# An encoder step on eight cores: GpSimd leaves the bridge into attention, and VectorE joins the differential maps

**Trace summary.** How to read it: one execution, slowest core, us unless ns; L and a number is a source line. 1 busy time by engine, 2 the same in 40 slices (tenths; PEclk the granted TensorE clock), 3 DMA queues, 4 the chain that set the end, 5 groups by cost and what they waited for, 6 DMA issues and landing times.

```text
span 1192.5 us, 15754 instructions; the slowest of 8 cores (1182.4 to 1192.5 us)
## 1 busy us (share of the span) xinstructions
PE 1132.8 (95%) x6188; PEld 975.6 (82%) x6188; DVE 672.9 (56%) x980; ACT 425.3 (36%) x752; POOL 303.1 (25%) x207
## 2 busy tenths in 40 slices
PE   6889999999999999999999968989999999999996
PEld 5668888888888888888888746878999888889996
DVE  6766666666666666666666597666655443332202
ACT  6843333333333333333332355544544332220001
POOL 0132222222222222222222256512323321000001
PEclk9899999999999999999999999999999999999998
DMA  9311111221111111111122620321302110969840
GB/s 263 128 53 53 53 54 53 54 54 53 54 53 54 53 53 54 54 54 53 54 53 54 171 81 1 122 61 42 105 21 94 34 42 25 338 238 293 295 131 19
DMA packets 48393, 106.54 MB, mean 89 GB/s; under 512 B 5696, under 2 KB 18496, under 8 KB 48192
## 3 DMA queue, kind: packets, MB, share of 16 engines
q1 hardware_dynamic: 48320, 105.54, 28.6%
HBM read 103.39 MB, written 2.13 MB: 88 GB/s over the span
## 4 chain that ended last, share of the span: by engine, by line
PE 83%; DVE 8%; ACT 4%; DMA 3%; issue 2%; POOL 1%; SPq 0%; DVEq 0%; ACTq 0%
PE ps L847 18%; PE ps L848 17%; PE ps L849 17%; PE ps L1027 12%; PE ps L1187 7%; PE ps L1209 3%; PE ps L1055 2%; PE ps L1132 2%; DMA raw<-w_v 1%; PE ps L1167 1%; PE ps L998 1%; DVE x L1862 1%; PE ps L1134 1%; DVE resid L1856 1%; DVE sq L1845 1%
## 5 line engine op out<-in xcount | busy, mean ns | idle before, releaser
L847 PE MATMUL ps<-operands_a,op_hi 128*128 128x512 f32 x352 | 137.9, 392 | 11.4 <-DVE b L1820 11.4
L1791 DVE TENSOR_TENSOR op_lo<-op_sum,op_hi 128x512 fp32r<-128x512 f32 x118 | 90.8, 782 | 97.2 <-POOL op_sum L2389 96.0
L848 PE MATMUL ps<-operands_a,op_hi 128*128 128x512 f32 x352 | 137.4, 390 | 0.0
L849 PE MATMUL ps<-operands_a,op_lo 128*128 128x512 f32 x352 | 137.4, 390 | 0.0
L2395 POOL TENSOR_TENSOR hidden<-hidden,rstd 128x512 f32<-128x512 f32 x44 | 68.9, 1568 | 261.5 <-ACT hidden L1425 261.5
L847 PE MATMUL ps<-hidden_r,wdh 128*128 128x512 f32 x320 | 125.2, 391 | 3.2 <-DVE wdl L1826 3.2
L848 PE MATMUL ps<-hidden_r,wdh 128*128 128x512 f32 x320 | 125.2, 391 | 0.0
L849 PE MATMUL ps<-hidden_r,wdl 128*128 128x512 f32 x320 | 125.1, 391 | 0.0
L1923 DVE TENSOR_TENSOR y<-ps,y 128x1024 f32<-128x1024 f32 x72 | 87.7, 1219 | 53.8 <-PE ps L849 53.8
L1388 ACT ACTIVATE hidden<-ps 128x512 f32<-128x512 f32 x80 | 47.8, 598 | 162.4 <-PE ps L849 160.8
L1027 PE MATMUL ps<-x,wh 128*128 128x512 f32 (+1 forms) x320 | 97.3, 377 | 0.2 <-POOL wl L2419 0.2
(11 more groups left out here) (266 smaller groups left out, 2315.9 us busy)
## 6 DMA issues: line engine op xcount, KB each, us to landing
w<-wg SPq DMA_DIRECT2D x22, 512.0 KB, 5.7
w<-wu SPq DMA_DIRECT2D x22, 512.0 KB, 5.9
w<-wd SPq DMA_DIRECT2D x22, 512.0 KB, 5.0
wd_raw<-wd SPq DMA_DIRECT2D x80, 128.0 KB, 2.4
a_raw<-wg SPq DMA_DIRECT2D x22, 256.0 KB, 3.8
a_raw<-wu SPq DMA_DIRECT2D x22, 256.0 KB, 4.8
op_sum<-wg SPq DMA_DIRECT2D x20, 256.0 KB, 4.2
op_sum<-wu SPq DMA_DIRECT2D x20, 256.0 KB, 2.6
```

Of the source, the lines that this page charges most:

```text
L847: pe.matmul(out, wa, xa, start=start, stop=False, skip_group_check=True)
L848: pe.matmul(out, wa, xb, start=False, stop=False, skip_group_check=True)
L849: return pe.matmul(out, wb, xa, start=False, stop=stop, skip_group_check=True)
L1791: dve.tensor_tensor(op_lo[:, op_slot(op), :, :], op_fp32(c, op), op_hi[:, op_slot(op), :, :].bitcast(F32), ALU.subtract).then_inc(op_ready, 1)
```

**Timings so far.**

| what | value |
|---|---|
| median of 3 runs | 1195.1 us (1194.56 to 1197.41) |
| profiled execution | 1194.32 us, span of its slowest core 1192.5 us |
| spans of the eight cores | 1182.4 to 1192.5 us |
| TensorE (PE) busy | 1132.8 us, 95% |
| VectorE (DVE) busy | 672.9 us, 56% |
| ScalarE (ACT) busy | 425.3 us, 36% |
| GpSimd (POOL) busy | 303.1 us, 25% |

**Computes.**

```python
def diff_attention(q, k, v, q_pos, k_pos, lam):
    scale = DIFF_HEAD_DIM ** -0.5
    q1, q2 = q[..., :DIFF_HEAD_DIM], q[..., DIFF_HEAD_DIM:]
    k1, k2 = k[..., :DIFF_HEAD_DIM], k[..., DIFF_HEAD_DIM:]
    ...
    w = attn_map(q1, k1) - lam * attn_map(q2, k2)      # two softmax maps, with a bias by distance
    return jnp.einsum('bhqk,bkhd->bqhd', w, v.astype(jnp.float32))

def encoder_layer(x, past, ...):
    h = x + 0.5 * rms_norm(swiglu(rms_norm(x, ff1_pre_g), ff1_w_gate, ff1_w_up, ff1_w_down), ff1_post_g)
    mix, rows = token_mixer(rms_norm(h, mix_pre_g), past, w_in, ..., w_out, lam_init)
    h = h + rms_norm(mix, mix_post_g)
    h = h + 0.5 * rms_norm(swiglu(rms_norm(h, ff2_pre_g), ff2_w_gate, ff2_w_up, ff2_w_down), ff2_post_g)
    return rms_norm(h, final_g), rows
```

**Patch.** GpSimd no longer scales `y`, adds pairs of squares or splits three of the four first weight pieces between feed-forward and attention: VectorE does the scaling and these splits, and TensorE sums every square by itself (8 sums for a tile where there were 4, and 8 for the second tile's output squares where VectorE's adds had left 3). In the heads VectorE multiplies the second map by a factor and adds it to the first (`merged`), so that TensorE turns one map and the tail. The tail's rows are processed on all 128 partitions.

```diff
-DVE_MIX = [("V", 1, 0)]
+DVE_MIX = [("V", 0, 0), ("V", 0, 1), ("K", 0), ("V", 1, 0)]
...
+SQUARES_AFTER = {1: (0, 1), 2: (2, 3), 3: (4, 5), 4: (6,), 5: (7,)}
+DVE_BRIDGE = [("add", 0, d) for d in range(KC)] + [("add", 1, d) for d in range(3)]
+DVE_BRIDGE += [("split", 0, ("V", 0, 0)), ("split", 0, ("V", 0, 1)), ("resid", 0, 0)]
 for _k in range(KC):
     DVE_BRIDGE += [("add", 1, _k + 3)] * (_k + 3 < KC) + [("resid", 0, _k + 1)] * (_k + 1 < KC) + [("low", 0, _k)]
-DVE_BRIDGE += [("resid", 1, 0)]
+DVE_BRIDGE += [("split", 0, ("K", 0)), ("resid", 1, 0)]
...
-POOL_BRIDGE = [("scale", 1), ("scale", 2), ("scale", 3), ("scale", 4), ("pair", 1), ("scale", 5), ("scale", 6), ("pair", 3),
-               ("scale", 7), ("pair", 5), ("pair", 7)]
+ACT_BRIDGE = [("square", 0, k) for k in range(KC)] + [("split", 0, ("V", 0, 0)), ("split", 0, ("V", 0, 1)), ("root", 0, 0)]
+ACT_BRIDGE += [("square", 1, 0), ("square", 1, 1)]
 for _k in range(KC):
+    ACT_BRIDGE += [("high", 0, _k)]
+    ACT_BRIDGE += [("square", 1, j) for j in ((2, 3), (4, 5), (6,), (7,), (), (), (), ())[_k]]
+    if _k == 5:
+        ACT_BRIDGE += [("split", 0, ("K", 0))]
+ACT_BRIDGE += [("root", 1, 0)] + [("high", 1, k) for k in range(KC)] + [("split", 1, ("Q", 0))]
...
+            def late_square_sum(k):
+                pe.wait_ge(out_sq, KC + k + 1)
+                pe.matmul(ps[:, KC - 1, :], ones[:], late_square(k), start=k == 0, stop=k == KC - 1).then_inc(late_summed, 1)
...
                 for k in range(KC):        # first_values(h)
...
-                    if (h, k) == (0, SUMS_AFTER):
-                        out_square_sums(1)
-                    if k % 2:
-                        if (h, k) == (0, 1):
-                            pe.wait_ge(y_done, Y_DONE + KC + 5)
-                        pe.wait_ge(pair_ready, KC // 2 * h + k // 2 + 1)
-                        pe.matmul(psC[:, h, :], ones[:], tmp[:, k // 2 % 2, tile(h)], start=k == 1, stop=k == KC - 1).then_inc(sums, 1)
+                    if h == 0:
+                        for j in SQUARES_AFTER.get(k, ()):
+                            late_square_sum(j)
+                    if (h, k) == (0, 0):
+                        pe.wait_ge(y_done, Y_DONE + KC + 5)
+                    pe.wait_ge(sq_ready, KC * (h + 1) + k + 1)
+                    pe.matmul(psC[:, h, :], ones[:], sq[:, k % 2, tile(h)], start=k == 0, stop=k == KC - 1).then_inc(sums, 1)
...
-                    for m in range(2):     # turn(e, g)
-                        pe.matmul(DT[:, c0:c0 + P], maps[:, e % 2, m, kc], D[:, m, :], start=x == 0 and m == 0, stop=m == 1,
-                                  skip_group_check=True)
-                    last = pe.matmul(DT[:, c0 + P:c0 + MQ], maps[0:2 * TAIL, e % 2, 2, kc], D_tail[0:2 * TAIL, :],
-                                     start=False, stop=True, skip_group_check=True)
+                    pe.matmul(DT[:, c0:c0 + P], maps[:, e % 2, 0, kc], D[:], start=x == 0, stop=True, skip_group_check=True)
+                    last = pe.matmul(DT[:, c0 + P:c0 + MQ], maps[:, e % 2, 2, kc], D_tail[:], start=False, stop=True,
+                                     skip_group_check=True)
...
-                    if 2 <= k <= SUMMED:
+                    if t == 0 and 2 <= k <= SUMMED:
...
-                        dve.tensor_tensor(y[:, k, c], y[:, k, c], rstd[:, c], ALU.mult).then_inc(scaled_v, 1)
-                        dve.wait_ge(scaled_v, t + 1)
-                    else:
-                        dve.wait_ge(scaled_p, (KC - 1) * t + k)
+                    dve.tensor_tensor(y[:, k, c], y[:, k, c], rstd[:, c], ALU.mult).then_inc(scaled_v, 1)
+                    dve.wait_ge(scaled_v, KC * t + k + 1)
...
+            def merged(e):
+                dve.wait_ge(de_done, 3 * e + 2)
+                dve.reciprocal(rl[:, 0:2], ls[:, 0:2]).then_inc(coef_ready, 1)
+                dve.wait_ge(coef_ready, 4 * e + 1)
+                dve.scalar_tensor_tensor(coef[:, 1:2], rl[:, 1:2], signs[:, 1:2], ls[:, 0:1], ALU.mult, ALU.mult).then_inc(coef_ready, 1)
+                dve.wait_ge(coef_ready, 4 * e + 2)
+                dve.scalar_tensor_tensor(maps[:, e % 2, 0, :], maps[:, e % 2, 1, :], coef[:, 1:2], maps[:, e % 2, 0, :],
+                                         ALU.mult, ALU.add)
...
-            for g in range(3):
+            for g in range(2):
                 turned_lo(2, g)
                 biased(3, g)
+            turned_lo(2, 2)
+            merged(3)
+            biased(3, 2)
             head_out(2)
...
-            split_lo(("V", 0, 0))
-            split_lo(("V", 0, 1))
-            for t in range(NT):
...
-                split_lo((("K", 0), ("Q", 0))[t])
+            split_lo(("Q", 0))
```

More of the change, by code:

```diff
@@ L264, in last_bank @@
     return d - 4 if t and d >= KC - 2 else d
-SUMS_AFTER = KC // 2
-DVE_BRIDGE = [("add", 0, d) for d in range(KC)] + [("add", 1, d) for d in range(3)] + [("resid", 0, 0)]
+SQUARES_AFTER = {1: (0, 1), 2: (2, 3), 3: (4, 5), 4: (6,), 5: (7,)}
+DVE_BRIDGE = [("add", 0, d) for d in range(KC)] + [("add", 1, d) for d in range(3)]
+DVE_BRIDGE += [("split", 0, ("V", 0, 0)), ("split", 0, ("V", 0, 1)), ("resid", 0, 0)]
 for _k in range(KC):
     DVE_BRIDGE += [("add", 1, _k + 3)] * (_k + 3 < KC) + [("resid", 0, _k + 1)] * (_k + 1 < KC) + [("low", 0, _k)]
-DVE_BRIDGE += [("resid", 1, 0)]
+DVE_BRIDGE += [("split", 0, ("K", 0)), ("resid", 1, 0)]
 for _k in range(KC):
     DVE_BRIDGE += [("resid", 1, _k + 1)] * (_k + 1 < KC) + [("low", 1, _k)]
-ACT_BRIDGE = [("square", 0, k) for k in range(KC)] + [("square", 1, k) for k in range(3)] + [("root", 0, 0)]
+ACT_BRIDGE = [("square", 0, k) for k in range(KC)] + [("split", 0, ("V", 0, 0)), ("split", 0, ("V", 0, 1)), ("root", 0, 0)]
+ACT_BRIDGE += [("square", 1, 0), ("square", 1, 1)]
 for _k in range(KC):
-    ACT_BRIDGE += [("high", 0, _k)] + [("square", 1, _k + 3)] * (_k + 3 < KC)
-ACT_BRIDGE += [("root", 1, 0)] + [("high", 1, k) for k in range(KC)]
-POOL_BRIDGE = [("scale", 1), ("scale", 2), ("scale", 3), ("scale", 4), ("pair", 1), ("scale", 5), ("scale", 6), ("pair", 3),
-               ("scale", 7), ("pair", 5), ("pair", 7)]
+    ACT_BRIDGE += [("high", 0, _k)]
[3 more added lines that the diff above has]
+ACT_BRIDGE += [("root", 1, 0)] + [("high", 1, k) for k in range(KC)] + [("split", 1, ("Q", 0))]
 def build_program(nc):
@@ L348, in build_program @@
         tri = at("tri", [P, 3, P], F32R)
-        D = at("D", [P, 2, P], F32)
+        D = at("D", [P, P], F32)
         D_tail = at("D_tail", [P, TAIL], F32)
@@ L467, in build_program @@
             sem(n) for n in ("sq_ready", "sums", "ln_done", "rstd_ready", "xh_ready", "x_ready", "r_ready"))
-        pair_ready, out_sq, out_sum, out_sums, scaled_v, scaled_p, hq_ready, turned, row_done, row_ready = (
-            sem(n) for n in ("pair_ready", "out_sq", "out_sum", "out_sums", "scaled_v", "scaled_p", "hq_ready", "turned",
+        out_sq, out_sum, out_sums, late_summed, scaled_v, hq_ready, turned, row_done, row_ready = (
+            sem(n) for n in ("out_sq", "out_sum", "out_sums", "late_summed", "scaled_v", "hq_ready", "turned",
                              "row_done", "row_ready"))
@@ L533, in v_split, with late_square @@
             return vh[pair % 2][:, t, :], vl[pair % 2][:, t, :]
+        def late_square(k):
+            return (sq, tmp)[k // 2 % 2][:, k % 2, tile(1)]
         def add_past(engine, unit):
@@ L805, in _ @@
             sp.wait_ge(sq_ready, 3 * KC)
-            sp.wait_ge(sums, KC)
+            sp.wait_ge(sums, NT * KC)
             sp.wait_ge(hq_ready, 1)
@@ L973, in last_out, with out_square_sums @@
                     if d == 2:
[L974 to L985, removed]
+                        out_square_sums()
+            def out_square_sums():
+                bank = ps[:, KC - 2, :]
+                pe.wait_ge(y_done, Y_DONE + KC - 1)
+                pe.wait_ge(out_sum, SUMMED - 1)
+                pe.matmul(bank, ones[:], sq[:, 0, tile(0)], start=True, stop=False)
+                pe.wait_ge(out_sq, KC - 1)
+                pe.matmul(bank, ones[:], sq[:, 1, tile(0)], start=False, stop=False)
+                pe.wait_ge(out_sq, KC)
+                pe.matmul(bank, ones[:], tmp[:, 0, tile(0)], start=False, stop=True).then_inc(out_sums, 1)
+            def late_square_sum(k):
+                pe.wait_ge(out_sq, KC + k + 1)
+                pe.matmul(ps[:, KC - 1, :], ones[:], late_square(k), start=k == 0, stop=k == KC - 1).then_inc(late_summed, 1)
             def first_values(h):
                 if h == 0:
-                    pe.wait_ge(mix_ready, 2)
+                    pe.wait_ge(mix_ready_v, 2)
                     pe.wait_ge(y_done, Y_DONE + KC + 2)
@@ L1398, in bridge @@
                     act.wait_ge(y_done, Y_DONE + KC * t + k + 1)
-                    if 2 <= k < KC - 1:
-                        act.wait_ge(out_sum, (SUMMED - 1) * t + k - 1)
-                    out = tmp[:, 0, tile(t)] if k == KC - 1 else sq[:, min(k, 1), tile(t)]
+                    if t == 0:
```

(85 more changed lines are left out.)

**Predicted.** TensorE was taken to limit the heads (busy 86.2 of 89 us) and, after the change, the bridge. The sum was 1195.1 - 8 (heads) - 5 (bridge) = 1182 us, range 1175 to 1189.

**After the run.** Run time went down by 1.3%.

The kernel takes 1181.9 us (median of 4 runs, 1178.75 the lowest) against 1196.3 us for the kernel before in the same comparison. The ratio is 0.9866, 95% interval 0.984 to 0.9891: 16 us less (13 to 19). The forecast was 1182 us. The profiled execution took 1178.75 us, the span of its slowest core is 1177.0 us, and the cores lie between 1169.3 and 1177.0 us. One of the four executions of each kernel was disturbed (1294.58 us, with one die at a lower clock, and 1257.67 us) and is in these medians, which are 1180.8 and 1195.1 us without it, while the ratios leave such executions out. So differences between kernels are taken from the ratio to the kernel before, times 1196 us; by it the kernel after stands at 1180 us.

The account below looks back on a forecast made before the run.

Parts of the forecast that it names:

- The heads: Differential heads, 951 to 1040 us: joining the maps first removes TensorE matmuls, net -8 us.
- The bridge: Feed-forward to attention, 670 to 770 us: with GpSimd quiet, attention begins about 5 us earlier, hardly more.
- The failed step: Differential heads: two of four map matmuls go, 0.32 us a block, times 8 blocks and 4 heads, 10.2 us.
- The term given back: Last differential head: VectorE's extra pass stands ahead of the tail's scores, so TensorE waits some 2 us more.
- VectorE's joining pass: Differential heads: one more 128x1024 pass a head, estimated at 1.3 us, hidden in idle time for heads 0 to 2.
- the 3.2 us wait: Bridge: TensorE's wait for adds and sums ahead of the sum of squares, 3.2 us, expected to go.
- The other side: Bridge and last heads: TensorE's unhidden 11.2 us and a longer chain of the last heads give 1199 us; slower 0.04.

**Why the prediction came out right, and which terms of it were wrong.**

**The total.** The forecast was 1195.1 - 8 - 5 = 1182 us; 1181.9 us was measured. The order of the two terms holds, but neither size does, and the misses go opposite ways, so that the total came so close is luck. The heads, forecast at 8 us, gave 9.6 us in the traces, and 12.2 us (8.1 to 16.4) when they alone were changed. The bridge, forecast at 5 us, gave 2.4 us in the traces, and 2.9 us (0.6 to 5.0) alone. Another 2 to 3 us between the two traces arose before the code that was changed.

**Main cause: TensorE has 16 us less to do in the differential heads, where it is the limit.** A key block's turn took 0.64 us for two maps and 0.31 us for the tail before, and takes 0.33 and 0.12 us after: 0.50 us less in each of 32 blocks. The change in the heads alone, put on the kernel before, saves 12.2 us by the ratio 0.9898 (0.9863 to 0.9932). In the stretch from the first turn to the second feed-forward, the time that is neither idle nor lost to the clock fell from 97.9 to 82.3 us.

**The failed step: the tail was left out of the sum.** The prediction took 10.2 us from the second map's matmuls (half of the 0.64 us, times 32) and nothing from the tail, whose rows grow from 8 to 128 with the same two matmuls. The larger part of the work that went is the tail's. In the kernel after, turning the tail from 8 rows again makes its two matmuls 0.31 us instead of 0.12 and the 128-row pair behind them 0.42 instead of 0.33. Turning the joined map twice brings all the matmuls back, at 0.55 us for four. By durations the second map is worth 32 x 0.22 = 7.0 us and the tail's rows 32 x 0.28 = 9.0 us; by TensorE's time in the heads they are worth 6.9 to 7.1 and 8.5 to 8.7 us. In the time of the whole kernel, bringing back the second turn cost 8.0 us and bringing back the 8 rows 5.3 us, each with about 4 us either way, which is too wide to rank them. Halving the 0.64 us was the slip: 0.09 us of it belonged to the step from 8 rows back to 128.

**The term given back was too small, which hid the slip.** The forecast had TensorE wait 2 us more at the last head. In the heads' stretch its idle time rose by 2.1 us (6.1 to 8.2), which is near; the wait ahead of the last turn went from 1.0 to 2.15 us. VectorE's joining pass takes 1.28 us, as estimated (1.3). What the forecast had at nothing is the clock: the loss in that stretch went from 1.8 to 5.8 us in the two traces. In the slowest core's last turn, behind the two waits of 2.4 and 2.15 us, the granted clock is 0.76 from 1014 to 1021 us, a mix of 2.4 and 1.2 GHz, and ten output-projection matmuls there take 2.20 us where the ten behind them take 1.23. So 15.6 us less work came out as 9.6 us of time: 2.1 us idle and 4.0 us clock were given back. That the change in the heads costs this clock is not shown: with the old heads and the new bridge the same stretch lost 4.0 us, with the new heads and the old bridge 3.2 us, and over the whole span the granted clock is 0.987 in both traces (mean of the cores).

**The bridge: right in mechanism, about twice too high.** Forecast were 5 us, with the 3.2 us wait gone and TensorE as the new limit. The wait is gone and TensorE's waits for slices fell from 10.1 to 1.8 us, but attention begins only 2.4 us earlier, counted from the last product that both kernels share; alone, the bridge's part saves 2.9 us (0.6 to 5.0). From that product to attention TensorE has 10.5 us more to do (88.7 to 99.2, means of the cores), against 9.2 us less idle time (18.1 to 8.9) and 3.7 us less lost to the clock (3.9 to 0.2). That TensorE became the limit is shown by leaving out the 13 added sums of squares (11.2 us of matmuls): the kernel is then 10.6 us faster still. That GpSimd's work was what slowed VectorE is shown by giving GpSimd 22 multiplications there on data that nobody uses: 14 us are lost, with the residual pass at 1.2 us in the mean against 0.75, and at 1.66 us beside GpSimd. The GPSIMD Engine Reference of the Trainium skill, section Key points, says that GpSimd shares its SBUF interfaces with VectorE and collides with instructions that take two inputs from SBUF. By that rule, the trace agrees: these are the passes that slowed, from 0.68 to 0.75 us up to 1.05 to 1.2.

**The other side.** The way to 1199 us had TensorE's 11.2 us not hidden. They are on the critical path, as the kernel without them shows; but the slower passes they replaced cost more, by the 2 to 3 us that the bridge is worth.

**What to carry to other kernels.**

Where TensorE is the limit, look at short-rowed matmuls between full ones: if the spare rows can hold zeros, using all 128 partitions can be cheaper than using 8. Read a mixed row of the chain as a sum that includes the change between the two forms, and do not halve it. When TensorE's work shrinks, count what it gives back as idle time and as clock; and when sums move from a helper engine to TensorE, price them at full, since the stretch may now be limited by it.

**What the runs showed that was not expected.**

- Two fp32 matmuls of 4 columns took 0.31 us from 8 rows and 0.12 us from 128 rows, with 128-row matmuls on both sides; the pair of 128 columns behind them took 0.42 us after 8 rows and 0.33 us after 128. The page "TensorE: Matmul & The Clock Gate" of the Trainium skill, section Why this matters for your kernels, gives a single matmul with K=32 (K is the number of rows) the same time as one with K=128. In this mix of 8 and 128 rows the trace differs, 0.31 against 0.12 us, and the measurement decides.
- The weight load of the 8-row form is itself short (182 ns, against 190 ns for 128 rows). So the extra time lies in the sequence of loads and matmuls, not in one load. Which rule of overlap is behind it was not tested apart.
- All eight cores lost clock in the heads after the change (5.1 to 6.9 us each), and four of them lost at most 0.1 us before. The order of events suggests that the longer waits brought the clock down. But in the kernel with the old heads and the new bridge seven of eight cores lost 1.7 to 6.8 us in the same stretch, so the cause stays open.
